# First mixer: two-term readouts, earlier drives and softmax by heads; residual matmuls in the routing, and half a down matrix loaded there

## What was changed

- The readout of a quad takes two terms per hop instead of four: GpSimd combines its four products into a real and an imaginary part first. The skip term `d * u` moves from a diagonal matmul to VectorE (`skip_added`), and the diagonal is no longer loaded.
- The drives, the last value projection and the turns of q and k take other places in the engines' orders. Scores use three banks in turn; the softmax is done head by head, with negated scores and a minimum; the gate matmuls stand between scores, readout 4 and the turns of the probabilities.
- In routing, the filler matmuls give way to the residual's matmuls, which now open the sums in banks 4 to 7. The residual's home in `keep` is then free and takes the first half of expert 4's down matrix; only the other half goes to its slot later. The count of the fullest expert is read earlier on VectorE.
- The convolution's input weights are laid out in 24 units of one part and one block of 128 columns, four to a tile, so a tile is one contiguous 16 KB row per partition. The waits of layer 1's first expert loads follow the new order.

The core of the rest:

```diff
-qc, qs = [quad(7168), quad(10272)], [quad(12832), quad(11552)]
+xx = [quad(7168), quad(12832)]
+qc, qs = quad(10272), quad(11552)
...
+        if n == EARLY_DOWN:
+            sp.dma_start(down_at(l, n % DLAG)[:, 2 * D:4 * D],
+                         w_down[l][:, bass.ds(n, 1), 2 * D:4 * D]).then_inc(ld_down[n % DLAG], 16)
+            return
...
     def conv_tile(j):
-        which, half = (1, 2, 0)[j % 3], j // 3
-        sp.dma_start(ring[:, 1 + j, :].rearrange("p (k n) -> p k n", k=KD),
-                     w_conv[:, :, which * D + half * 512:which * D + half * 512 + 512]
-                     ).then_inc(ld_mix1[j], 16)
+        sp.dma_start(ring[:, 1 + j, :], A["w_in_conv"][j]).then_inc(ld_mix1[j], 16)
...
+            if l == 1 and u > 0:
+                sp.wait_ge(b_done, 4 * u)
...
-                sp.wait_ge(b_done, 4)
+                sp.wait_ge(cz_done, 2)
...
-                sp.wait_ge(b_done, 8)
+                sp.wait_ge(cz_done, 6)
...
+            if l == 1 and u < 2:
+                sp.wait_ge(cz_done, (3, 7)[u])
...
-                sp.wait_ge(glu_done, CHW)
+                sp.wait_ge(glu_done, 3)
+        sp.wait_ge(h_free, l + 1)
+        sp.wait_ge(hn_ready, NT * (l + 2))
+        sp.dma_start(half_down, w_down[l][:, bass.ds(EARLY_DOWN, 1), 0:2 * D]).then_inc(ld_half, 16)
...
+    def residual_in(l, n):
+        for t in range(NT):
+            for c in ((0, 1, 3), (2,))[n]:
+                o = bank[4 + c][:, t * 256:(t + 1) * 256]
+                if l == 0:
+                    last = pe.matmul(o, ident, h[:, t, c * 256:(c + 1) * 256], start=(t == 0), stop=False)
+                else:
+                    last = pe.matmul(o.rearrange("p (q k) -> p q k", k=KD), ident,
+                                     h_k[:, t, :, 32 * c:32 * c + 32].rearrange("p k q -> p q k"),
+                                     start=(t == 0), stop=False)
+        if n == 1:
+            last.then_inc(h_free, 1)
     def route(l):
...
-        pe.matmul(bank[5][:, 0:NE], earlier, chosen[:, 0, :], start=True, stop=True)
-        pe.matmul(bank[5][:, NE:2 * NE], ones, chosen[:, 0, :], start=True, stop=False)
-        pe.matmul(bank[4][:, 0:NE], ones, chosen[:, 0, :], start=True, stop=False)
-        keep_warm(2, ident, cst[:, 0:512])
+        pe.matmul(bank[1][:, 0:NE], earlier, chosen[:, 0, :], start=True, stop=True)
+        residual_in(l, 0)
+        pe.wait_ge(RS["gshift"], NT * l + 2)
+        residual_in(l, 1)
...
-        pe.matmul(bank[5][:, NE:2 * NE], earlier, chosen[:, 1, :], start=False, stop=True
-                  ).then_inc(RS["rank_done"], 1)
-        pe.matmul(bank[4][:, 0:NE], ones, chosen[:, 1, :], start=False, stop=True
-                  ).then_inc(RS["count_done"], 1)
+        for t in range(NT):
+            pe.matmul(bank[1][:, NE:2 * NE], (ones, earlier)[t], chosen[:, t, :], start=(t == 0), stop=(t == 1))
+        for t in range(NT):
+            last = pe.matmul(bank[1][:, 2 * NE:3 * NE], ones, chosen[:, t, :], start=(t == 0), stop=(t == 1))
+        last.then_inc(RS["rank_done"], 1)
     def gather(S, q, j):
...
-                                 d[:, f * D + c * 256:f * D + c * 256 + 256], start=(f == 0), stop=(f == 3))
+                                 (first if first is not None and f < 2 else d)[:, f * D + c * 256:f * D + c * 256 + 256],
+                                 start=(f == 0), stop=(f == 3))
...
     def experts(l):
...
-            if n == PRELOAD:
-                residual_in(l)
...
-                add_back(S, n - 1, (n - 1) % 2, n == 1, False)
+                add_back(S, n - 1, (n - 1) % 2, False, False)
...
-                down(S, n, n % 2, down_at(l, n % DLAG))
+                if n == EARLY_DOWN:
+                    pe.wait_ge(ld_half, 16 * (l + 1))
+                down(S, n, n % 2, down_at(l, n % DLAG), first=half_down if n == EARLY_DOWN else None)
...
-    TURN_BANK = (1, 0, 1)
-    SCORE_BANK = (4, 5, 6, 7, 0, 1)
-    def turn_qk():
-        pe.wait_ge(qk_ready, 1)
-        for j in range(QCH):
-            if j < 2:
-                pe.wait_ge(qkv_copied, 5 + j)
-            else:
-                pe.wait_ge(qkT_copied, 2)
-            for w3 in range(2):
-                for t in range(NT):
-                    last = pe.transpose(bank[TURN_BANK[j]][:, (2 * w3 + t) * P:(2 * w3 + t + 1) * P],
-                                        qkv[:, t, w3, j * P:(j + 1) * P], ident)
-            last.then_inc(qkT_done, 1)
+    TURN_BANK = (1, 3, 1)
+    SCORE_BANK = (7, 1, 0)
+    def turn_qk(j):
+        if j == 0:
+            pe.wait_ge(qk_ready, 1)
+            pe.wait_ge(qkv_copied, 5)
+        elif j == 1:
+            pe.wait_ge(ypre_ready, 2)
+        else:
+            pe.wait_ge(qkT_copied, 2)
+        for w3 in range(2):
+            for t in range(NT):
+                last = pe.transpose(bank[TURN_BANK[j]][:, (2 * w3 + t) * P:(2 * w3 + t + 1) * P],
+                                    qkv[:, t, w3, j * P:(j + 1) * P], ident)
+        last.then_inc(qkT_done, 1)
     def scores(hh):
...
-        o = bank[SCORE_BANK[hh]]
+        o = bank[SCORE_BANK[hh % 3]]
...
+        elif hh == 1:
+            pe.wait_ge(qkT_copied, 6)
+        elif hh == 2:
+            pe.wait_ge(qkv_copied, 6)
+        else:
+            pe.wait_ge(score_copied, hh - 2)
...
+    wg = ring[:, 0, 0:CHW * SSM_W].rearrange("p (c n) -> p c n", c=CHW)
+    def gated(c):
+        if c == 0:
+            pe.wait_ge(ld_mix0[4], 16)
+        pe.wait_ge(gelu_ready, c + 1)
+        for m in range(CHW):
+            last = pe.matmul(bank[4 + m // 2][:, (m % 2) * SEQ:(m % 2 + 1) * SEQ], wg[:, c, m * P:(m + 1) * P],
+                             yT[:, c, :], start=(c == 0 and m % 2 == 0), stop=(c == CHW - 1 and m in (1, 3, 4)))
+            if c == CHW - 1 and m in (1, 3, 4):
+                last.then_inc(glu_done, 1)
     def turn_g():
...
-            pe.wait_ge(ld_att, 64)
-            pe.wait_ge(direct_ready, 1)
+            pe.wait_ge(c0_ready, 2)
+            pe.wait_ge(c_ready, 1)
+        pe.wait_ge(q_ready, a + 1)
...
-            pe.wait_ge(gelu_ready, a - 1)
-        pe.matmul(y[:, 0:SEQ], d_diag[:, a, :], u_hop[:, a].rearrange("p s t -> p (s t)"), start=True, stop=False)
-        pe.matmul(y[:, HOPS:2 * HOPS], direct[:, a, :], u_hop[:, a, 1, :], start=False, stop=False)
-        if a == 0:
-            pe.wait_ge(c_ready, 1)
-            pe.wait_ge(minus_ready, 2)
-        pe.wait_ge(q_ready, a + 1)
-        terms = ((0, qc[a % 2], 0), (2, qs[a % 2], 1), (1, qs[a % 2], 0), (1, qc[a % 2], 1))
+            pe.wait_ge(ypre_ready, a - 1)
+        if a == 3:
+            pe.wait_ge(qkT_copied, 4)
...
-            weights = out_c[hop] + [minus_c[hop]]
-            for n, (w, q, part) in enumerate(terms):
+            for part in range(2):
...
-                    last = pe.matmul(y[r:r + 32, hop * HOPS:(hop + 1) * HOPS], weights[w][:, 4 * a + x, :],
-                                     q[:, x, part, :], start=False, stop=(hop == 1 and n == 3))
-        last.then_inc(y_done, 1)
+                    pe.matmul(y[r:r + 32, hop * HOPS:(hop + 1) * HOPS], out_c[hop][part][:, 4 * a + x, :],
+                              xx[a % 2][:, x, part, :], start=(part == 0), stop=(hop == 0 and part == 1))
+        if a == 0:
+            pe.wait_ge(direct_ready, 1)
+        pe.matmul(y[:, HOPS:2 * HOPS], direct[:, a, :], u_hop[:, a, 1, :], start=False, stop=True
+                  ).then_inc(y_done, 1)
...
+        pe.wait_ge(prob_ready, hh + 1)
...
-        half, c = m // 4, m % 4
...
-            pe.wait_ge(ld_mix1[3 * half + part], 32)
+            unit = 3 * m + part
+            pe.wait_ge(ld_mix1[unit // 4], 32)
...
-            w = ring[:, 1 + 3 * half + part, :].rearrange("p (k n) -> p k n", k=KD)
+            w = ring[:, 1 + unit // 4, (unit % 4) * UNIT:(unit % 4 + 1) * UNIT].rearrange("p (k n) -> p k n", k=KD)
...
-                last = pe.matmul(o, w[:, k, c * P:(c + 1) * P], hT[:, k, :], start=(k == 0), stop=(k == KD - 1))
+                last = pe.matmul(o, w[:, k, :], hT[:, k, :], start=(k == 0), stop=(k == KD - 1))
...
     def route(l):
...
-        counted = bank[5][:, 0:2 * NE].rearrange("p (t n) -> p t n", t=NT)
+        counted = bank[1][:, 0:2 * NE].rearrange("p (t n) -> p t n", t=NT)
...
+        dve.tensor_reduce(cmax, bank[1][:, 2 * NE:3 * NE], AX.X, ALU.max)
+        dve.drain()
+        dve.tensor_copy(flag[:, :], cmax).then_inc(s["route_ready"], 1)
...
-        dve.wait_ge(s["count_done"], l + 1)
-        dve.tensor_reduce(cmax, bank[4][:, 0:NE], AX.X, ALU.max)
-        dve.drain()
-        dve.tensor_copy(flag[:, :], cmax).then_inc(s["route_ready"], 1)
     def select(S, q, places):
...
+    def skip_added(c):
+        dve.wait_ge(y_done, c + 1)
+        if c >= 2:
+            dve.wait_ge(gelu_ready, c - 1)
+        dve.scalar_tensor_tensor(out=ypre[:, c % 2, :], in0=uT[:, c, :], scalar=d_bglu[:, 0, c:c + 1],
```

(165 more changed lines are left out.)

26 lines of the change are left out of this document (8 added, 18 removed).

## The program it belongs to

```python
def even_mixer(h, ...):                       # layer 0
    proj = h @ w_in                           # 640 columns u, then q, k, v of 6 heads x 64
    attn = dilated_attention(rms_norm(q, q_norm) * HD ** -0.5, rms_norm(k, k_norm), v)
    # s5_mixer: 40 groups x 16 channels, 64 complex states each
    bu = einsum(u, b_bar); states = associative_scan(bu)          # over the tokens
    y = gelu(einsum(states, c).real + d_skip * u)
    ssm = y * sigmoid(y @ w_glu + b_glu)
    return concatenate([ssm, attn], -1) @ w_out

def conv_mixer(h, ...):                       # layer 1
    proj = h @ w_in                           # 3 parts of 1,024: b_gate, c_gate, z
    return (b_gate * conv3(c_gate * z)) @ w_out

for layer in range(2):
    h = h + mix(rms_norm(h))
    h = h + hier_moe(rms_norm(h))             # top-1 of 4 groups, top-2 of 8 experts in it,
                                              # silu(x @ w_g) * (x @ w_u) @ w_d, d_expert 512
```

## Baseline

| | before |
|---|---|
| median of 3 runs | 1177.52 us (1176.74 to 1177.99) |
| profiled execution: own time / span | 1179.52 us / 1177.7 us |
| TensorE busy | 899.6 us (76%) |
| VectorE, ScalarE, GpSimd busy | 206.6, 142.9, 39.2 us |
| moved by DMA | 440.44 MB, mean 374 GB/s |
| mean granted TensorE clock | 0.89 |

### Its profile

One profiled execution on the slowest core, in us unless ns is written; L12 is line 12 of the kernel. 1 busy time (PEld: TensorE's weight loads), 2 busy tenths in 40 slices (PEclk: granted clock), 3 DMA queues, 4 the chain that ended last, 5 costly groups with the idle time before them and its releaser, 6 DMA issues.

```text
span 1177.7 us, 20927 instructions
## 1 busy us (share of the span) xinstructions
PE 899.6 (76%) x9502; PEld 548.4 (47%) x9502; DVE 206.6 (18%) x483; ACT 142.9 (12%) x332; POOL 39.2 (3%) x25
## 2 busy tenths in 40 slices
PE   9979998676666766766689999978667576677665
PEld 6657465343333433333358866644333343333333
DVE  7876231000000000000032214100000000000000
ACT  4324021000000000000020002100000000000001
POOL 1631000000000000000000000000000000000000
PEclk9999999898887789788799999989987988877879
DMA  9335789999999999999999553999999999999996
GB/s 352 141 139 242 330 329 421 422 422 422 423 422 420 423 423 422 423 423 422 420 381 381 217 214 146 404 421 423 423 422 422 422 420 425 423 421 424 423 420 285
DMA packets 62656, 440.44 MB, mean 374 GB/s; under 512 B 6496, under 2 KB 8544, under 8 KB 21728
## 3 DMA queue, kind: packets, MB, share of 16 engines
q1 hardware_dynamic: 62560, 439.00, 90.2%
HBM read 437.93 MB, written 1.05 MB: 373 GB/s over the span
## 4 chain that ended last, share of the span: by engine, by line
SPq 52%; PE 27%; DMA 16%; issue 2%; DVE 1%; POOL 1%; ACT 0%; POOLq 0%; DVEq 0%
SPq L318 43%; DMA ring<-in_w_expert_up 13%; SPq L325 9%; PE psum L848 6%; PE psum L517 4%; PE psum L651 3%; PE psum L469 2%; DMA ring<-in_w_in_conv 2%; PE psum L561 2%; PE psum L634 2%; PE psum L501 1%; PE psum L825 1%; PE psum L865 1%; DMA ring<-in_w_in_even 1%; PE psum L792 1%
## 5 line engine op out<-in xcount | busy, mean ns | idle before, releaser
L517 PE MATMUL psum<-ring,keep 128*32 128x256 f32 x4096 | 330.6, 479 | 240.6 <-issue 122.6
L517 PEld LDWEIGHTS psum<-ring,keep 128*32 128x32 f32 x4096 | 158.4, 132 | 399.0 <-issue 210.1
L1025 DVE TENSOR_TENSOR stage<-stage,psum 128x128 f32<-128x128 f32 x64 | 18.4, 287 | 757.9 <-ACT stage L1385 757.9
L561 PE MATMUL psum<-ring,keep 128*32 128x256 f32 x1536 | 92.8, 382 | 1.3 <-ACT keep L1390 1.3
L848 PE MATMUL psum<-keep,ring 128*128 128x256 f32 x384 | 83.7, 380 | 4.1 <-DMA ring<-in_w_in_conv 2.4
L1385 ACT ACTIVATE stage<-psum 128x128 f32<-128x128 f32 x64 | 17.7, 277 | 566.4 <-PE psum L517 566.4
L848 PEld LDWEIGHTS psum<-keep,ring 128*128 128x128 f32 x384 | 72.7, 190 | 14.7 <-DMA ring<-in_w_in_conv 3.0
L537 PE MATMUL psum<-stage,keep 32*128 32x256 f32 x1024 | 75.0, 407 | 1.0 <-ACT stage L1396 1.0
L501 PEld LDWEIGHTS psum<-keep 128*128 128x128 f32 x512 | 63.7, 203 | 16.4 <-issue 16.4
L501 PE MATMUL psum<-keep 128*128 128x128 f32 x512 | 69.4, 292 | 0.8 <-DVE keep L1007 0.8
L561 PEld LDWEIGHTS psum<-ring,keep 128*32 128x32 f32 x1536 | 45.4, 109 | 41.4 <-issue 17.0
(11 more groups left out here) (226 smaller groups left out, 575.6 us busy)
## 6 DMA issues: line engine op xcount, KB each, us to landing
ring<-in_w_expert_gate SPq DMA_DIRECT2D x128, 1024.0 KB, 30.2
ring<-in_w_expert_up SPq DMA_DIRECT2D x128, 1024.0 KB, 31.5
ring<-in_w_expert_down SPq DMA_DIRECT2D x48, 2048.0 KB, 31.9
stage<-in_w_expert_down SPq DMA_DIRECT2D x14, 2048.0 KB, 32.2
ring<-in_w_in_conv SPq DMA_DIRECT2D x6, 2048.0 KB, 20.0
ring<-in_w_in_even SPq DMA_DIRECT2D x2, 2048.0 KB, 13.8
ring<-in_w_out_even SPq DMA_DIRECT2D x2, 2048.0 KB, 10.6
stage<-in_w_expert_down SPq DMA_DIRECT2D x8, 512.0 KB, 24.5
```

The lines of the kernel that those rows point to most:

```text
L517: last = pe.matmul(bank[0][c * CAP:(c + 1) * CAP, 0:256], x[:, k, :], both[:, k, :, c * P:(c + 1) * P], start=(k == 0), stop=(k == KD - 1))
L561: last = pe.matmul(bank[3][c * CAP:(c + 1) * CAP, 0:256], turned[b][:, f * CAP:(f + 1) * CAP], d[:, f * D + c * 256:f * D + c * 256 + 256] ...
```

## On the chip

Change in run time: -0.71%.

| | before | after |
|---|---|---|
| median of four runs, same chip | 1177.76 us | 1170.10 us (1168.41 to 1170.42) |
| ratio, 95% interval | | 0.9929 (0.9912 to 0.9947) |
| profiled execution: own time / span | 1179.52 / 1177.7 us | 1170.00 / 1168.0 us |
| GpSimd busy | 39.2 us | 53.6 us |
| moved by DMA | 440.44 MB, 374 GB/s | 440.07 MB, 377 GB/s |

The account below looks back on a forecast made before the run. Expert stages were taken to wait for memory, each after a compute chain, so time falls by chain savings and bytes moved into idle time: 1177.5 - 12.5 - 5 - 2.4 + 1 = 1158.6; predicted 1158.5 us, between 1152 and 1168.

Parts of the forecast that it names:

- VectorE done with quad 4's scans: Layer 0's mixer: with drives 2 to 4 some ten us earlier, scans end about 84 us instead of 92.7.
- output projection starts: Layer 0's mixer: the output projection was put at 103 us, before at 115.8; 12.5 us gained.
- half a down matrix, both layers: Expert stages: 1.05 MB loaded in the queue's idle stretch, 2.5 us off each stage, 5 us in all.
- waits for convolution tiles: Layer 1, convolution's input projection: its two waits for tiles go, 2.4 us, since one tile holds a block's three parts.
- residual in the routing: Layer 1's routing: eight matmuls, about 7 us at half clock, replace a 3.58 us filler; 1 us charged in all.
- the hole ahead of the output projection: Layer 0's mixer: softmax by heads and the gate matmuls inside it would close it, with the projection at 103 us.
- The expert stages wait for memory: Both expert stages: weights stream at 420 to 423 GB/s from 177 to 589 us; each stage begins after a compute chain.

## Looking back

### Why the prediction was wrong

The direction was right and the sum too large by some 11 us. The kernel gained 7.7 us by its medians and 9.7 us between the two traces (1177.7 and 1168.0 us). In the traces the mixer became 5.2 us shorter (4.6 by the run that put the old mixer back), layer 0's routing 0.7, the expert stages 5.5, where half a down matrix is loaded ahead of them, and the stretch of the convolution 3.0; a longer routing in layer 1 gave 4.7 back. The terms:

| step of the forecast | forecast | measured |
|---|---|---|
| VectorE done with quad 4's scans | 84 us | 84.7 us |
| output projection starts | 103 us, 12.5 earlier (12.8 by the row, 115.8 us) | 110.6 us, 5.2 earlier |
| half a down matrix, both layers | -5 us | -5.5 us (both expert stages, all causes) |
| waits for convolution tiles | -2.4 us | -3.0 us (the stretch from the input projection to the logits) |
| residual in the routing | +1 us in all | +4.7 us in layer 1, -0.7 us in layer 0 (whole routing) |

**The failed step: from the scans to the output projection.** That the scans of quad 4 would be done about 84 us by earlier drives was right to 0.7 us, and TensorE's waits for VectorE were rightly seen. The forecast then took the hole ahead of the output projection as closed and allowed 19 us from the scans to the projection; it took 25.9. The kernel before had needed 23.1 us there, so the forecast counted on 4 us from the closed hole; even with the clock kept up by filler it took 23.0. Two things were missed, both on TensorE.

First, from the first score to the output projection TensorE has about 21 us of its own work (scores, 25 gate matmuls of 11.5 us, readout 4, the turns and products of the probabilities): 89.5 to 110.6 us in the changed kernel, 86.2 to 107.4 with a filler, with only 0.8 us idle. In the kernel before, the same stretch took 23.1 us, so it became only 2.0 us shorter. Splitting the softmax by heads can't shorten what TensorE does itself. Even with scores at 84.8 us and full clock (the last value projection moved ahead and filler before the readout that follows) the projection started at 107.2, not 103.

Second, the reordering left TensorE with nothing to do for 4.8 us while VectorE scaled q and k, just ahead of that work. Its granted clock then was 0.51 from 78 to 84.7 us (1.2 GHz nearly all of that time), and the last value projection's first half took 4.9 us for 2.75. In the kernel before there was a like fall (0.50 from 84 to 90 us), but TensorE had work for only 3.8 of those 6 us. With filler matmuls in the idle stretch and nothing else changed the clock stayed at 1.00, the output projection started 3.2 us earlier and the span fell by 3.4 us, to 1164.6 (by the times the gain is not clear of the noise). Putting the value projection in the idle stretch instead moved the scores 4.7 us earlier and gained only 1.0 us in the chain, because the half clock came again after the next wait of 2.2 us and stood on the scores and gate matmuls. The Trainium skill, page "TensorE: Matmul & The Clock Gate", section "What's actually happening", states that TensorE after idling runs at 1.2 GHz and returns to 2.4 GHz once it has been busy for a while; the traces agree where the idle stretch was 4.8 us, but clock 0.50 also followed gaps of only 0.84 and 0.35 us in layer 1's routing.

**The mis-sized term: the residual in layer 1's routing.** The forecast said that the eight residual matmuls would take about 7 us at half clock against a filler of 3.58, and yet charged 1 us. They took 7.3 us, and the step from the router's logits to the first freed slot grew from 12.6 to 17.3 us; with only layer 1's routing put back the matmuls that rank the tokens came 4.2 us sooner after the logits, and the freed slot 2.4 us sooner, as a fall of the clock took 1.6 us back. Half clock, the reason given, was only part of it. In layer 1 the residual is read with a stride, and that read alone is as slow: the group took 7.2 to 7.3 us in five kernels, in one of them with the granted clock at 1.00 throughout, and as long at clock 1.00 in the kernel before, beside expert 8, where memory hid it. In stored order the same sixteen instructions take 3.70 us at clock 1.00 and 6.3 to 6.5 at 0.50 for most or all of them. By these figures the stored order without the full clock gives back 1 us, the full clock without the stored order 0.1, and only both together 3.6. The Trainium skill, page "SBUF — State Buffer", section "Door 1: The DMA port swizzle (why `[64,N]` ≈ `[32,N]`)", says that successive reads from different 16-byte lines are slower; the strided matmuls at twice the time, at clock 1.00, agree. In layer 0 the residual is read as it is stored and nothing was lost: the gather started 0.9 us later after the logits (7.5 us for 6.6), but took 3.8 us at clock 1.00 for 5.4 partly at 0.50 before. That the clock stayed up because the residual kept TensorE busy is likely and was not tried alone.

**What was right.** The expert stages wait for memory, so a chain that ends earlier is passed on whole: with the filler the freed slot came 3.2 us earlier and the span fell by 3.4. The expert stage of layer 0 took 2.1 us less, near the 2.5 us forecast for the half matrix, but that was not tried alone; in layer 1 the run without it gives 1.2 to 2.3 us, and the rest of the 3.5 us by which that stage is shorter is not explained. The convolution no longer waits for tiles. That expert weights are requested later (100.9 us for 99.5) was not foreseen and cost nothing: the queue still had idle time from 154 to 158 us. It is the chain and not the queue that sets layer 0: with the old mixer under the rest of the change, weights were asked for 1.7 us earlier and the freed slot still came 4.6 us later.

### What to carry to other kernels

When a wait is removed ahead of an engine's long stretch, sum that engine's own work to the end of the chain first; here TensorE's 21 us were the floor in every run of the new order. Look at where a new order leaves TensorE idle, and what stands right behind it: an idle stretch of 5 us cost 3 us more in what followed, and a filler won that back, but a later gap can take it again. Work that was hidden behind memory has a price that no one has read yet: before moving it onto the chain, read its rows for what an instruction takes there.

### What the runs showed of the hardware

A float32 matmul of 128x256 whose moving operand is read with a stride of 128 elements was issued every 0.44 us or so at granted clock 0.50 and at 1.00; read in order, every 0.23 us at 1.00. The granted clock fell to 0.50 after idle stretches of 4.8 and 2.2 us, and after shorter ones too. In layer 1's routing all eight kernels have gaps of 0.84 and 0.35 us close together, and in six of them the clock fell within about 3 us of the second; in the other two it fell later, in the gather, after a further gap of 0.60 us. In layer 0's routing gaps of 0.78 and 0.35 us were followed by a fall 1.4 us later in one kernel, and by none in the changed one.

TensorE's wait of 4.8 us in the changed kernel is for two VectorE operations of 128x768 that scale q and k. They took 3.01 and 2.01 us beside GpSimd's products; in the kernel before, one took 3.01 us beside GpSimd and the other 0.94 with GpSimd idle. GpSimd's two further operations for a quad took 1.79 and 1.99 us beside VectorE's scaling, for 1.27 and 1.26 after the last scans.
